# Sample-path matmuls of a RetNet/gMLP step on full 128-row and 128-column tiles

## What was changed

Three tiles grow from 16 to 128 rows or columns. `vsb` and `kmb` get 128 partitions, of which 16 are written by the program after a clearing at the start. The masked queries `qTm` become a flat row of 640 columns, of which the first 512 are the old two blocks of 16 x 16 and the last 128 stay zero; a read-out takes 128 columns starting at its own 16. The read-out writes all 128 rows of its PSUM bank, of which rows 0 to 15 are read. `gts` shrinks to one head to make room, with a wait for the reader of the head before.

```diff
-        vsb = [at(f"vsb{i}", b0 + 9792 + 1024 * i, [NS, 512], BF16) for i in range(2)]
-        kmb = [at(f"kmb{i}", b0 + 11840 + 512 * i, [NS, 256], BF16) for i in range(2)]
+        vsb = [at(f"vsb{i}", b0 + 9792 + 1024 * i, [128, 512], BF16) for i in range(2)]
+        kmb = [at(f"kmb{i}", b0 + 11840 + 512 * i, [128, 256], BF16) for i in range(2)]
...
-        qTm = [at(f"qTm{i}", b0 + 12928 + 1024 * i, [128, 2, NS, NS], BF16) for i in range(2)]
+        qTm = [at(f"qTm{i}", b0 + 12928 + 1280 * i, [128, 640], BF16) for i in range(2)]
+        qTd = [q[:, 0:512].rearrange("p (a b c) -> p a b c", a=2, b=NS) for q in qTm]
...
                 for dt in range(2):
-                    ins = pe.matmul(bank[SPOS][0:NS, :], qTm[h % 2][:, dt, u, :], s1b[w % 2][:, dt, :],
+                    q0 = NS * (NS * dt + u)
+                    ins = pe.matmul(bank[SPOS], qTm[h % 2][:, q0:q0 + 128], s1b[w % 2][:, dt, :],
                                     start=(u == 0 and dt == 0), stop=(u == NS - 1 and dt == 1))
...
+                        elif h == 0:
+                            act.wait_ge(zero_pool, 1)
+                        act.activation(vsb[h % 2][0:NS, :], src, AF.Copy).then_inc(sp_act, 1)
...
-                dve.tensor_tensor(qTm[h % 2][:], qTs[:].unsqueeze(2).to_broadcast([128, 2, NS, NS]),
+                dve.tensor_tensor(qTd[h % 2], qTs[:].unsqueeze(2).to_broadcast([128, 2, NS, NS]),
...
-                pool.tensor_scalar(kmb[w % 2][:], qkb[h % 2][:, 256:512], dk16[:, u:u + 1], 1.0, ALU.mult, ALU.mult)._wait_ge(qkb_dve, h + 1).then_inc(km_pool, 1)
+                pool.tensor_scalar(kmb[w % 2][0:NS, :], qkb[h % 2][:, 256:512], dk16[:, u:u + 1], 1.0, ALU.mult, ALU.mult)._wait_ge(qkb_dve, h + 1).then_inc(km_pool, 1)
...
+                if h > 0:
+                    pool.wait_ge(strn_dve, strn_no[('g', h - 1)] + 1)
+                pool.tensor_tensor(gts[:], son[:], ssg[h % 2][:], ALU.mult)._wait_ge(son_act, h + 1).then_inc(sgt_pool, 1)
...
+            for i in range(2):
+                step(pool.memset(kmb[i][:], 0.0))
+                step(pool.memset(vsb[i][:], 0.0))
+                step(pool.memset(qTm[i][:], 0.0))
             step(pool.memset(mhalf[:], -0.5))
+            pool.sem_inc(zero_pool, 1)
```

More of the change, by code:

```diff
@@ L156, in build_program @@
         qkb = [at(f"qkb{i}", b0 + 7744 + 1024 * i, [NS, 512], BF16) for i in range(2)]
-        vsb = [at(f"vsb{i}", b0 + 9792 + 1024 * i, [NS, 512], BF16) for i in range(2)]
-        kmb = [at(f"kmb{i}", b0 + 11840 + 512 * i, [NS, 256], BF16) for i in range(2)]
+        vsb = [at(f"vsb{i}", b0 + 9792 + 1024 * i, [128, 512], BF16) for i in range(2)]
+        kmb = [at(f"kmb{i}", b0 + 11840 + 512 * i, [128, 256], BF16) for i in range(2)]
         qTs = at("qTs", b0 + 12864, [128, 2, NS], BF16)
-        qTm = [at(f"qTm{i}", b0 + 12928 + 1024 * i, [128, 2, NS, NS], BF16) for i in range(2)]
-        son = at("son", b0 + 14976, [NS, 512], F32)
-        gts = at("gts", b0 + 17024, [NS, 2048], BF16)
-        gTs = at("gTs", b0 + 21120, [128, 16, NS], BF16)
+        qTm = [at(f"qTm{i}", b0 + 12928 + 1280 * i, [128, 640], BF16) for i in range(2)]
+        qTd = [q[:, 0:512].rearrange("p (a b c) -> p a b c", a=2, b=NS) for q in qTm]
+        son = at("son", b0 + 15488, [NS, 512], F32)
+        gts = at("gts", b0 + 17536, [NS, 512], BF16)
+        gTs = at("gTs", b0 + 18560, [128, 16, NS], BF16)
         cbT = at("cbT", a0, [128, 16, 128], F32)
@@ L288, in build_program @@
         km_pool = sem("km_pool")
+        zero_pool = sem("zero_pool")
         srstd_pool = sem("srstd_pool")
@@ L584, in tensor_program @@
                         h = n // 4 - 1
-                        sample_T(('g', h), gts[:, h * 512:(h + 1) * 512], 4, (sgt_pool, h + 1))
+                        sample_T(('g', h), gts, 4, (sgt_pool, h + 1))
                     if n == NU and c > 1:
@@ L598, in tensor_program @@
                 if tc == 6:
-                    sample_T(('g', 3), gts[:, 3 * 512:4 * 512], 4, (sgt_pool, 4))
+                    sample_T(('g', 3), gts, 4, (sgt_pool, 4))
                 if tc == 8:
@@ L742, in sample_in @@
                             act.wait_ge(su_full, NS * (h - 1))
-                        act.activation(vsb[h % 2][:], src, AF.Copy).then_inc(sp_act, 1)
+                        elif h == 0:
+                            act.wait_ge(zero_pool, 1)
+                        act.activation(vsb[h % 2][0:NS, :], src, AF.Copy).then_inc(sp_act, 1)
                     else:
@@ L928, in sample_q @@
                     dve.wait_ge(dm_ld, 16)
+                    dve.wait_ge(zero_pool, 1)
                 dve.tensor_copy(qTs[:], v3(bankb[Z][:, 0:2 * NS], 2))._wait_ge(strn_full, no + 1).then_inc(strn_dve, 1)
@@ L1180, in sample_gated @@
                 pool.wait_ge(sp_act, 3 * h + 3)
-                pool.tensor_tensor(gts[:, h * 512:(h + 1) * 512], son[:], ssg[h % 2][:], ALU.mult)._wait_ge(son_act, h + 1).then_inc(sgt_pool, 1)
+                if h > 0:
+                    pool.wait_ge(strn_dve, strn_no[('g', h - 1)] + 1)
+                pool.tensor_tensor(gts[:], son[:], ssg[h % 2][:], ALU.mult)._wait_ge(son_act, h + 1).then_inc(sgt_pool, 1)
             for hf in range(2):
```

## The computation

```python
# one token per sample: q, k (256), v (512), state s0 (256 x 512)
s1 = exp(lg) * s0 + k.T @ v        # outer product; s1 is an output
o = q @ s1                         # read-out (the reference's q@s0*decay + (q.k)v)
y = (silu(g) * norm(o)) @ w_out
```

## Where the time went without the edit

| | before |
|---|---|
| median of 3 runs | 1256.37 us (1253.65 to 1449.73) |
| profiled execution | 1256.75 us |
| span of its slowest core | 1255.2 us |
| TensorE matmul busy | 1163.7 us, 93% |
| TensorE weight load busy | 510.9 us, 41% |
| VectorE busy | 775.6 us, 62% |
| ScalarE busy | 444.9 us, 35% |
| GpSimd busy | 520.9 us, 41% |
| granted TensorE clock, slowest core | 0.982 |

### One profiled run, no edit

The page is one execution under the profiler, slowest core; times in us unless marked ns, Lnnn a source line. Parts: engine busy times, 40 slices in busy tenths (PEclk is TensorE's granted clock), DMA queues, the critical chain, the costliest instruction groups (busy, mean ns, idle before and its releaser), DMA issues.

```text
span 1255.2 us, 17214 instructions; the slowest of 8 cores (1240.1 to 1255.2 us)
## 1 busy us (share of the span) xinstructions
PE 1163.7 (93%) x5866; PEld 510.9 (41%) x5866; DVE 775.6 (62%) x1186; ACT 444.9 (35%) x643; POOL 520.9 (41%) x699
## 2 busy tenths in 40 slices
PE   1989999999899999997887999999999999999997
PEld 0333434444344433442333444444444444444443
DVE  0446656666666656663847875755567658555676
ACT  0245545555455545552321233333310233333200
POOL 3345646556365646562322230433332206433322
PEclk9989999999999999998998999999999999999999
DMA  9996585548575677578594449814454682322322
GB/s 158 194 220 196 159 221 148 186 167 184 185 179 189 175 191 180 169 205 209 160 232 167 171 149 179 180 27 77 79 94 155 132 143 53 87 51 53 85 101 103
DMA packets 72088, 188.01 MB, mean 150 GB/s; under 512 B 7088, under 2 KB 15568, under 8 KB 65584
## 3 DMA queue, kind: packets, MB, share of 16 engines
q0 software_dynamic: 8496, 54.66, 26.7%
q1 hardware_dynamic: 46096, 98.69, 25.6%
q10 hardware_dynamic: 17408, 33.56, 7.3%
HBM read 180.53 MB, written 61.01 MB: 192 GB/s over the span
## 4 chain that ended last, share of the span: by engine, by line
PE 78%; DMA 11%; DVE 5%; issue 3%; POOL 2%; ACT 1%; SPq 0%; DVEq 0%; POOLq 0%; ACTq 0%
PE ps L666 17%; PE ps L539 14%; PE ps L423 8%; PE ps L421 7%; PE ps L632 7%; PE ps L434 7%; DMA ss<-sb_stu 4%; DMA sb_slab<-w 3%; DMA sb_R<-x 2%; PE ps L518 2%; PE ps L485 2%; PE ps L472 2%; PE ps L402 2%; PE ps L508 1%; PE ps L468 1%
## 5 line engine op out<-in xcount | busy, mean ns | idle before, releaser
L666 PE MATMUL ps<-sb_XT,sb_slab 128*128 128x512 bf16 x1024 | 232.4, 381 | 2.8 <-ACT sb_gelu L829 2.8
L421 PE MATMUL ps<-sb_XT,sb_slab 128*128 128x512 bf16 x512 | 124.3, 388 | 26.9 <-DMA sb_identb<-ident 26.9
L666 PEld LDWEIGHTS ps<-sb_XT,sb_slab 128*128 128x128 bf16 x1024 | 98.0, 98 | 111.9 <-ACT sb_gelu L829 2.9
L1268 POOL TENSOR_TENSOR sb_YT<-sb_gelu,sb_mixt 128x512 bf16<-128x512 f32 x64 | 81.2, 1268 | 148.1 <-DVE sb_mixt L1088 140.9
L539 PE MATMUL ps<-sb_slab,sb_gTi 128*128 128x512 bf16 x512 | 117.2, 387 | 6.7 <-DMA sb_slab<-w 6.7
L434 PE MATMUL ps<-sb_slab,sb_XT 128*128 128x512 bf16 x512 | 122.7, 383 | 0.0
L423 PE MATMUL ps<-sb_slab,sb_XT 128*128 128x512 bf16 x512 | 121.1, 380 | 0.0
L1177 POOL TENSOR_TENSOR sb_gt<-sb_on,sb_sg 128x512 bf16<-128x512 f32 x64 | 81.0, 1265 | 95.0 <-ACT sb_on L729 94.9
L632 PE MATMUL ps<-sb_slab,sb_XT 128*128 128x512 bf16 x512 | 114.3, 385 | 2.1 <-ACT sb_gvs L813 2.1
L539 PE MATMUL ps<-sb_slab,sb_YT 128*128 128x512 bf16 x512 | 111.4, 379 | 1.7 <-POOL sb_YT L1268 1.7
L724 ACT ACTIVATE sb_s1b<-sb_stu 128x1024 bf16<-128x1024 f32 x64 | 67.6, 1057 | 122.7 <-DVE sb_stu L892 120.9
(11 more groups left out here) (146 smaller groups left out, 1858.9 us busy)
## 6 DMA issues: line engine op xcount, KB each, us to landing
sb_slab<-w POOLq DMA_DIRECT2D x47, 1024.0 KB, 13.7
sb_stu<-st SPq DMA_DIRECT2D x64, 512.0 KB, 4.7
ss<-sb_stu ACTq DMA_DIRECT2D x64, 512.0 KB, 5.0
gscr<-sb_gTo SPq DMA_DIRECT2D x64, 128.0 KB, 4.1
sb_gTi<-gscr SPq DMA_DIRECT2D x16, 512.0 KB, 5.3
sb_R<-x SPq DMA_DIRECT2D x16, 512.0 KB, 5.8
x1scr<-sb_R SPq DMA_DIRECT2D x16, 512.0 KB, 3.0
sb_R<-x1scr SPq DMA_DIRECT2D x16, 512.0 KB, 3.9
```

Source lines behind the costliest of these rows:

```text
L421: ins = pe.matmul(pt, col[s % 6][:, i, k, :], XT[:, b, k, :], start=(k == 0), stop=(k == 7))
L666: ins = pe.matmul(pt, col[sl % 6][:, t, k, :], XT[:, 2 * hf + bl, k, :], start=(k == 0), stop=(k == 7))
L1268: pool.tensor_tensor(YT[:, 4 * u[1] + u[2], 512 * u[3]:512 * u[3] + 512], gelu[q % 3][:], mixt[q % 2][:], ALU.mult).then_inc(yt_pool, 1)
```

## Expected

The prediction took TensorE to bound the first layer, with VectorE second. It summed 1256 - 26 (shape changes removed) + 3 (VectorE's allowance) = 1233 us, 8 times in 10 between 1226 and 1246 us.

## Measured

Change in run time: -1.4%.

The changed kernel took 1236.62 us (median; 1236.19 to 1240.84) against 1255.01 us of the kernel before in the same runs. The ratio is 0.9864, 95% interval 0.9844 to 0.9884, so the kernel is 1.4% or 17 us faster. The ratio leaves out the executions in which the cores of one die ran at a lower granted clock than the others, such as one of 1449.73 us of the kernel before, which its median counts, so that the medians lie 18.4 us apart.

What follows compares the result with a forecast made beforehand.

Steps and rivals of the forecast that it cites:

- Step 1: First layer, unit of about 8 us: TensorE bounds it, VectorE second; excess at four places comes from the change of shape.
- four excesses: Longer TensorE steps: projection to outer product 0.09 us, to retention output 0.10, to read-out 0.10, to next projection 0.11.
- Step 2: First layer: 0.40 us a unit, on the path, is taken away; over 64 units at most 26 us.
- Step 3: VectorE after the outer product, every second unit (rotated queries or keys): slack some 0.3 us; 3 us taken off the gain.
- Step 4: Kernel start: the zeroing lies on GpSimd while TensorE still waits for loads, so it costs nothing.
- The feared 1259 us: Strongest other side: the excesses are semaphore latencies and stay; clears delay GpSimd's first rotations about 3 us; kernel 1259 us.

## Review

### Why the prediction was right, and what it missed

**The main cause.** The kernel is 17 us faster (ratio 0.9864) because TensorE no longer changes between tile classes four times in each of the first layer's 64 units. Each change put about 0.1 us between two matmuls that otherwise start 0.216 us apart, and the weight load at such an edge started with its matmul and not some 0.2 us ahead of it. Without the changes a unit takes 7.57 us in place of 7.98. With the outer products alone on 128 rows a unit took 7.77 us, with the read-outs alone on 128 columns 7.78 us, so the halves add up to the whole. With the outer product on 64 rows its cost was back in full; a read-out on 96 columns had none. The 112 zero rows and 112 useless columns cost TensorE nothing: with 512 moving columns, matmuls of the same shape start 0.22 us apart with 128 rows and 0.23 us with 16, and 0.216 us apart with 128 columns and with 16.

**Step 1: TensorE sets the pace, and its excess steps come from the change of shape.** Right. The prediction read four excesses (0.09 to 0.11 us) from one unit and argued that the last one has no wait to explain it. The size, 0.40 us, was measured as 0.41.

**Step 2: it is saved in all 64 units, at most 26 us.** Too much, and this is the term that was mis-sized. At 0.41 us for the 63 steps between units the sum is 25.8 us, and the cores gained 16.8 us on average. These stretches do not pay in full:
- The first four units gained nothing (-1.1 us, for 1.6 us expected; between -1.1 and 0.7 us in all the changed kernels that were run). The DMA engines are 0.96 to 0.97 busy in the first 100 us of both kernels, and at unit 3 VectorE's state sum waits 2.7 to 8.4 us for the load of the stored state, with TensorE behind it. The prediction did not set this stretch apart, though the page of before shows it: DMA at 9 tenths in the first three slices.
- The three head changes, the units in which the sample rows of a new head are projected, lost 2.4 us, for a gain of 1.2 us expected. TensorE stands idle 2.6 to 3.0 us there for VectorE's rotations, through a chain of its own first projection, ScalarE and VectorE, which the change does not shorten. At that wait the granted clock fell to 1.2 GHz in 22 of 24 cases, against 8 of 24 before, and each fall costs 1.6 us: 14 more falls over 8 cores are 14 x 1.6 / 8 = 2.8 us a core. With 12 matmuls laid into the wait whose result nobody reads the clock never fell, the cores were 4.6 us earlier at the last unit, and the kernel took 1234.3 us (ratio 0.9828). So the falls need the wait; why they became more frequent stays open. One of the three waits grew from 2.73 to 3.01 us, the other two kept their length.
- The five units after each head change gained 3.4 us for 6.2 expected. Other waits end last there: TensorE's wait for VectorE's masked scores grew from 0.84 to 1.14 us, and that unit went from 8.56 to 8.46 us only; a unit later its wait for ScalarE grew from 0.35 to 0.53 us. In two more of the five, 16-row transposes of sample rows stand right behind the read-out, where 2 steps took 0.53 us before and after, so one of the four excesses stays.
- The last eleven steps gained 3.1 us for 4.5. One of them holds a wait of TensorE for weights, 6.7 us before and 6.3 us after on the slowest core.

**Step 3: VectorE takes back 3 us, in every second unit, where queries or keys are rotated.** Wrong in place. The units with rotations took the same 7.57 us as the others. The prediction put the slack of VectorE's stretch from the outer product to the next state update at 0.3 us and the shortening of that stretch at as much; from this no loss follows, so the 3 us were an allowance and not worked out. Read to the end, the slack was 409.55 - 409.17 = 0.38 us. One of the four excesses lies ahead of the outer product, so the stretch lost only 0.31 us of the 0.41, and 0.07 us of slack is left in the kernel after, between the end of the masked scores (400.14) and the matmul that reads them:

```profile
399.86 0.28 DVE L859 TENSOR_TENSOR sb_scb<-ps,sb_mask 128x128 bf16<-128x128 f32 x1
...
400.21 0.38 PE L463 MATMUL ps<-sb_vh,sb_kd 128*128 128x512 bf16 x1
```

VectorE did take back 0.3 us where no slack was left to begin with, in the unit behind each of the three head changes, some 0.9 us in all. That 3 us covered part of what was lost elsewhere was luck.

**Step 4: clearing the tiles at the start costs nothing.** The first state sum comes at 57.5 us in place of 57.3, so that held to 0.2 us. The feared 1259 us did not come: semaphore latency was not what stood in the four places.

**The sum.** 1233 us was forecast, 1236.6 measured, inside the range of 1226 to 1246. Of the 25.8 us, 9 did not come, and 3 had been allowed for. The head changes fell 3.6 us short (2.8 of them by the added clock falls), the first four units 2.7, the units behind the head changes 2.8, the last steps 1.4; the other stretches made up for some 1.5 us of this. So the forecast came near by a mechanism that was right and a loss that was put in the wrong place. Around the wait at the second head change the granted clock was 0.86 of the full one over 12 us, on all 8 cores, and 1.00 with the wait filled. The Trainium skill, page TensorE: Matmul & The Clock Gate, section HAM oscillation, has it that waits for data let TensorE's clock fall so that the work behind them starts at half speed; the traces agree for 22 of the 24 waits after the change, and in the kernel before for 8 of 24.

### What to carry to other kernels

- If narrow matmuls are strewn singly among full ones, compare the start-to-start distance at their edges with that inside a long group. An excess there can go by padding the operand with zeros to the full height or width, or perhaps by standing the narrow ones together, which was not tried here; the 16 matmuls of 16 columns in a row at the head changes do start 0.216 us apart (3.62 us for 16).
- Multiply a saving per repetition only by those repetitions that the saved engine paces; take out those at the start that wait for DMA, and those with a wait on another engine.
- After any speed-up look at the granted clock around the remaining waits of TensorE, core by core. A wait of some 3 us that had done no harm on most cores can start to, though it is hardly longer, and matmuls laid into it whose result nobody reads take the harm away.

### What the runs showed of the hardware

- A change of the stationary tile between 128 rows and 16 or 64, or between 128 columns and 16, costs about 0.1 us each way (0.31 in place of 0.216 us between starts). 96 columns cost nothing. 64 columns and 96 rows were not tried.
- At such a change the weight load starts with its matmul (both at 403.61 us for a 16-row tile, both at 391.53 us for a 64-row tile). Without a change of class it starts about 0.2 us ahead (401.57 for a matmul at 401.79 us, 392.51 for a 96-column tile at 392.73 us).
- At an idle time of TensorE of 2.6 to 3.0 us the granted clock fell for 3.4 us, but only in some cases: 8 of 24, 14, 20, 22, 22 and 23 of 24 in six kernels with nearly the same wait, and 0 of 24 where 12 matmuls filled it to 0.4 us or less. With 3.01 us it fell in 39 of 40 cases, with 2.60 and 2.73 us in 70 of 104.
- In the profiled executions all 8 cores ran dense matmuls at a mean granted clock of 0.98 to 0.99.
